# Early FFN pieces one block behind the modulation of their columns, with the weight split moved ahead of a slab

**Trace summary.** One profiled execution on the slowest core, in us unless ns is written; L12 is line 12 of the kernel. 1 busy time (PEld: TensorE's weight loads), 2 busy tenths in 40 slices (PEclk: granted clock), 3 DMA queues, 4 the chain that ended last, 5 costly groups with the idle time before them and its releaser, 6 DMA issues.

```text
span 2710.7 us, 37859 instructions
## 1 busy us (share of the span) xinstructions
PE 2643.8 (98%) x15259; PEld 2332.7 (86%) x15259; DVE 2135.4 (79%) x2322; ACT 1204.9 (44%) x1362; POOL 94.0 (3%) x131
## 2 busy tenths in 40 slices
PE   5999999999999999999999899999999999999998
PEld 4778999999999998888888888888987888888887
DVE  6869878788887887898897776586677888888866
ACT  6632444444444442231274522565455555454543
POOL 0000111111111110000000000000000000000000
PEclk9999999999999999999999899999999999999999
DMA  9977799998999987676573585342444555555563
GB/s 309 297 201 211 183 252 232 242 252 230 249 243 229 251 236 271 213 252 222 196 261 107 128 270 179 125 125 84 150 171 171 202 186 188 204 207 201 175 217 124
DMA packets 428940, 558.71 MB, mean 206 GB/s; under 512 B 22275, under 2 KB 280697, under 8 KB 428025
## 3 DMA queue, kind: packets, MB, share of 16 engines
q1 hardware_dynamic: 414156, 504.64, 57.7%
q0 software_dynamic: 14384, 51.92, 9.9%
q10 hardware_dynamic: 252, 0.10, 0.0%
HBM read 505.22 MB, written 13.63 MB: 191 GB/s over the span
## 4 chain that ended last, share of the span: by engine, by line
PE 78%; DVE 9%; issue 5%; ACT 3%; DMA 0%; DVEq 0%; ACTq 0%
PE py L1475 14%; PE py L1476 14%; PE py L1477 14%; PE pg L1475 3%; PE pg L1477 3%; PE pg L1476 3%; PE two L1937 2%; PE two L1938 2%; PE two L1939 2%; DVE sraw L2832 2%; DVE wl L2821 2%; PE py L1995 1%; PE py L1997 1%; PE py L1996 1%; ACT wh L1386 1%
## 5 line engine op out<-in xcount | busy, mean ns | idle before, releaser
L2379 DVE TENSOR_TENSOR wl<-raw,wh 128x1024 fp32r<-128x1024 f32 x252 | 308.1, 1223 | 111.7 <-ACT wh L1041 111.5
L1041 ACT ACTIVATE wh<-raw 128x1024 fp32r<-128x1024 f32 x252 | 265.7, 1055 | 287.6 <-DVE raw L2383 228.1
L2100 DVE TENSOR_TENSOR wl<-raw,wh 128x2048 fp32r<-128x2048 f32 x102 | 233.6, 2290 | 141.9 <-ACT wh L897 141.7
L897 ACT ACTIVATE wh<-raw 128x2048 fp32r<-128x2048 f32 x102 | 194.5, 1911 | 210.4 <-PE py L1477 103.9
L1475 PE MATMUL py<-ah,wh 128*128 128x512 f32 x704 | 274.1, 389 | 0.3 <-issue 0.3
L1477 PE MATMUL py<-ah,wl 128*128 128x512 f32 x704 | 273.9, 389 | 0.0
L1476 PE MATMUL py<-al,wh 128*128 128x512 f32 x704 | 273.9, 389 | 0.0
L1475 PE MATMUL py<-hh,wh 128*128 128x256 f32 (+1 forms) x784 | 236.0, 301 | 3.7 <-DVE hl L2177 3.5
L1476 PE MATMUL py<-hl,wh 128*128 128x256 f32 (+1 forms) x784 | 234.5, 299 | 0.0
L1477 PE MATMUL py<-hh,wl 128*128 128x256 f32 (+1 forms) x784 | 234.5, 299 | 0.0
L1475 PE MATMUL py<-fhs,wh 128*128 128x256 f32 x720 | 203.9, 283 | 0.4 <-DVE wl L2379 0.4
(11 more groups left out here) (503 smaller groups left out, 7104.5 us busy)
## 6 DMA issues: line engine op xcount, KB each, us to landing
raw<-in_ffn_w_out SPq DMA_DIRECT2D x84, 1024.0 KB, 5.2
chunk<-in_ada_w SPq DMA_DIRECT2D x160, 512.0 KB, 5.6
raw<-in_ffn_w_in SPq DMA_DIRECT2D x144, 512.0 KB, 7.5
raw<-in_ffn_w_in SPq DMA_DIRECT2D x58, 1024.0 KB, 5.0
sraw<-in_ffn_w_in SPq DMA_DIRECT2D x40, 1024.0 KB, 5.1
raw<-raw POOLq DMA_DIRECT2D x72, 512.0 KB, 5.9
raw<-in_ada_w SPq DMA_DIRECT2D x64, 512.0 KB
raw<-in_mix_w_in SPq DMA_DIRECT2D x30, 1024.0 KB
```

The source lines that it names most:

```text
L897: nc.scalar.activation(wh[:, slot % 2, :], raw[:, slot, :], ACT.Copy).then_inc(wh_ready, 1)
L1041: nc.scalar.activation(wh[:, slot, o:o + 1024], s_half(k, S_SRC[name]), ACT.Copy).then_inc(wh_ready, 1)
L2100: tt(wl[:, slot % 2, :], raw[:, slot, :], wh[:, slot % 2, :].bitcast(F32), ALU.subtract).then_inc(wl_ready, 1)
L2379: tt(wl[:, slot, o:o + 1024], s_half(k, S_SRC[forms(k)[pos]]), wh[:, slot, o:o + 1024].bitcast(F32), ALU.subtract).then_inc(wl_ready, 1)
```

**Old kernel.**

| | before |
|---|---|
| time, median of 3 runs (lowest to highest) | 2711.83 us (2709.99 to 2712.01) |
| profiled execution, its own time | 2712.6 us |
| its span | 2710.7 us |
| PE busy in the span | 2643.8 us (98%) |
| DVE busy in the span | 2135.4 us (79%) |
| ACT busy in the span | 1204.9 us (44%) |
| PE busy, 0 to 50 us | 25.46 us |
| PE busy, 50 to 100 us | 45.69 us |
| PE busy, 100 to 150 us | 49.83 us |
| PE busy, 150 to 200 us | 48.05 us |

**Reference program.**

```python
m_lat = (jax.nn.silu(c) @ ada_w[l] + ada_b[l]).reshape(b, N_MOD, 1, d)
m_ctx = (jax.nn.silu(c_ctx)[None, :] @ ada_w[l] + ada_b[l]).reshape(1, N_MOD, 1, d)
x = x + 0.5 * m_lat[:, 2] * swiglu(modulate(rms_norm(x, norm1_g[l]), m_lat[:, 0], m_lat[:, 1]),
                                   ffn1_w_in[l], ffn1_w_out[l])
# modulate(h, shift, scale) = h * (1.0 + scale) + shift
# swiglu(h, w_in, w_out): g, u = split(h @ w_in); (silu(g) * u) @ w_out
```

**Patch.** Pieces 0 and 1 of a block of columns are computed in the block that follows their modulation's rows, behind its third and fourth slab; piece 2 comes in the block after it, behind the first slab. Before, all three came two blocks later, behind the first three slabs. On ScalarE and VectorE the split of the pieces' weights is moved ahead of the split of the block's fourth slab.

```diff
@@ ScalarE
                     nc.scalar.activation(hh[:, :, t, :], pair(hf[:, t % 2, :]), ACT.Copy).then_inc(hh_ready, 1)
+                early_split(b - 1)
                 if b < BLOCKS:
                     static_split(4 * b + 3)
-                early_split(b - 1)
-                if b < BLOCKS:
                     static_split(4 * b + 4)
                     rows_out(b)
                     static_split(4 * b + 5)
@@ TensorE
                         ada_rows(b, j)
                     if j == 0:
                         mods_turn(b - 1)
-                    if b >= 2 and j < 3:
-                        early_ffn(b - 2, j)
-            for k in range(3):
-                early_ffn(BLOCKS - 1, k)
+                    if b >= 2 and j == 0:
+                        early_ffn(b - 2, 2)
+                    if j >= 2:
+                        early_ffn(b - 1, j - 2)
+            early_ffn(BLOCKS - 1, 2)
```

**Predicted.** PE was taken to bound the stretch from about 60 us on. Some 3 us in the first block and stalls of 0.95 us a block put the last slab 5 to 6 us later: 2717.3 us, range 2711.3 to 2721.5.

**After the run.** About level: a run takes 0.26% more time than it did.

| | before | after |
|---|---|---|
| time, median (lowest to highest, runs) | 2711.36 us (2709.91 to 2712.01, 9) | 2718.32 us (2717.50 to 2719.94, 9) |
| ratio after / before, 95% interval | | 1.0026 (1.0018 to 1.0034) |
| span of the profiled execution | 2710.7 us | 2715.7 us |
| second turning (the first one behind the idle first block) | 60.63 us | 62.93 us |
| last slab's first matmul | 155.06 us | 159.49 us |

A forecast was written before the change was run, and what follows sets the result against it.

The forecast's parts named there:

- A new wait in each block: Later blocks: PE wants the first moved piece 6.9 us after the turning, VectorE's chain ends near 7.85; stall about 0.95 us.
- Over five or six blocks, 5 us: PE's stalls of about 0.95 us a block, taken over five or six blocks, cost 5 us.
- The idle first block takes the moved pieces: 24 of a block's 72 matmuls, 5.5 us, fall into the idle first block; the next turning comes some 3 us later.
- The last slab comes 5 to 6 us later: End of the stretch: the last slab comes 5 to 6 us later, with the same chain behind it.
- The gain is lost at the end of the stretch: Last pieces still wait for the last modulation and split; one piece covers that chain, not three, so moved pieces earn nothing.
- The delay reaches the end: After the stretch PE stays busy, so the last slab's delay of 5 to 6 us reaches the kernel's end.

**Why the prediction was right.**

The main cause of the 7 us: TensorE now asks for a block's early pieces before VectorE has split their weights. It waits 0.65 to 0.67 us in each of six blocks and 4.68 us before the last block's pieces, and behind that long wait it runs eleven matmuls at the lower of its two clock levels (1.2 GHz; granted clock 0.55 and 0.59), which costs 2.36 us more. With VectorE's split cut to its first half in five blocks, which takes the wait away there, the time fell from 2718.3 to 2714.1 us and the block's period from 17.18 to 16.38 us. With the last block alone put back to the old order, which brings that wait back to 1.27 us and keeps the clock at its full level, it fell to 2716.0 us. These two gains, 4.3 and 2.3 us, add up to nearly the whole loss, though the two runs overlap in the last block and no run has both. With the split's move alone, and TensorE in its old order, the kernel took 2711.7 us, as before: the loss does not come from the moved split or from the transfers.

Point by point:

- **A new wait in each block, 0.95 us by the prediction.** Right, and nearly in size. VectorE's chain starts 0.45 us after the turning and ends at 7.70, close to the 7.85 that was worked out. TensorE's next start would have come at 138.40 + 0.23 - 131.69 = 6.94 us, as worked out (6.9). So the start is held up by 0.81 us, which the profile shows as 0.65 us of idle time, and the matmul behind it loses another 0.1.
- **Over five or six blocks, 5 us.** Too much: over the five blocks up to the seventh turning the delay grew by 3.88 us. The step that was off is that the old blocks follow each other without a gap. TensorE was held up for a moment there too, at each block's last slab (at 91.50 and 124.38 us of the trace before, 0.17 us of it is idle time). Counted from start to start, the five new waits cost 4.6 us, and the old ones, 1.3 us in the same five blocks, no longer occur.
- **The idle first block takes the moved pieces, and the turning behind it comes some 3 us later.** Measured 2.30 us. That is cheap for 5.5 us of matmuls, and this is where the change does gain.
- **The last slab comes 5 to 6 us later, with the same chain behind it.** The prediction does not write this sum out: 3 us and five or six waits of 0.95 us, less the 2.74 us of the one piece that is still ahead at the last slab (12 of a block's 72 matmuls), make 5.0 to 6.0. Measured 159.49 - 155.06 = 4.43 us, smaller because both terms above came out smaller. The chain behind it is the same: from the last slab to the last block's first piece 172.23 - 159.49 = 12.74 us, before 12.77.
- **The gain is lost at the end of the stretch, since the last pieces still wait for the last modulation.** Right. Three pieces used to cover that chain and left a wait of 1.27 us; now one does, and the wait is 4.68 us.
- **Nothing was said of the clock.** This is the term that was missing: 2.36 us. With the last block alone put back to the old order, the wait was 1.27 us, the granted clock stayed at 1.00, and the same pieces took 8.30 us in place of 10.65.
- **The delay reaches the end.** Right: the stretch ends 6.76 us later, and the medians differ by 6.96.

So the mechanism was right, but that the forecast of 2717.3 us came within 1.0 us of the measured 2718.3 is partly luck: a delay put about 1 us too high and a clock term of 2.36 us left out have opposite signs. The range alone proves little, since its lower end (2711.3 us) reaches the time of the kernel before.

The same wait shows its price when the split is left behind the fourth slab and only the pieces are moved: TensorE then waits 4.2 us in each steady block, the clock falls behind each of these waits, and the kernel took 2754.8 us.

What stays open: of the 3.88 us over five blocks, the new waits less the old ones make 3.4. The other 0.5 us is spread over the remaining matmuls, which start 0.2314 us apart on average in place of 0.2298; no run singles out why.

**What to carry to other kernels.**

Work that is moved earlier to fill an idle stretch has two ends: look at what it was covering where it stood. Here pieces that had hidden the last chain of ScalarE and VectorE were spent on the first block, and TensorE then waited at the end. Before a consumer is moved ahead, add up the producer's chain from the event that starts both, against the consumer's work from the same event; here a chain that came 0.65 to 0.8 us too late in every block cost 3.88 us over five blocks, more than the 3.2 us (5.5 of work less 2.30 of delay) that the idle block at the start gave. A long wait of TensorE is to be priced with the slower matmuls behind it, not by its length alone.

**What the runs showed of the hardware.**

The fall of TensorE's clock cost half as much as the wait before it: after 4.68 us of idle TensorE the granted clock was 0.55 and 0.59 in the next two windows, matmuls of 512 columns followed each other at 0.43 us in place of 0.23, and 2.36 us were lost on top of the wait. The waits of 0.65 us in the steady blocks, and those of 1.27 and 2.54 us at the end of the stretch with the last block in its old order, left it at 1.00.

The length of one wait does not decide it alone. In the first block, where TensorE waits often, waits of the same length had different matmuls behind them, here before the change and then after it:

```profile
46.58 0.69 PE L1530 MATMUL two<-wh,csp 128*128 128x512 f32 x1 [1.66 <-DVE wl L2100]
47.06 0.63 PE L1531 MATMUL two<-wl,csp 128*128 128x512 f32 x1
```

```profile
45.59 0.51 PE L1529 MATMUL two<-wh,csp 128*128 128x512 f32 x1 [1.65 <-DVE wl L2100]
45.94 0.39 PE L1530 MATMUL two<-wl,csp 128*128 128x512 f32 x1
```

Before the change the matmuls behind 1.66 us of waiting stood 0.43 us apart, and the granted clock from 46 to 50 us was 0.59; after it, behind 1.65 us, they stood 0.23 us apart, and the clock was 1.00 there and 0.62 in the next 4 us.

The Trainium skill, page "TensorE: Matmul & The Clock Gate", section "Wait — 56ns, not 53.3ns?", gives 426.7 ns from start to start for 512 columns at 1.2 GHz and 215.7 ns at 2.4 GHz. The trace agrees with the first (0.43 us); at the full clock this kernel's float32r matmuls (`fp32r` in the rows, the rounded 32-bit type) start 0.23 us apart, somewhat more than the page has, and the trace decides.
